# Order of small token-tile steps on VectorE and ScalarE, and of the gain multiply on GpSimd, in a two-layer encoder

### What is the reference?

```python
for i in range(2):
    h = rmsnorm(x, g[0])
    mix = windowed_gqa_sink(...) if i == 0 else diff_attention(...)
    o = concatenate([mix, memory_attention(...)]) @ w_out
    x = x + rmsnorm(o, g[1])                  # residual
    h = rmsnorm(x, g[2])
    if i == 0:
        f = (silu(h @ wg) * (h @ wu)) @ wd    # width 3584
    else:
        logits = h @ w_router
        top_v, top_e = top_k(logits, 2)
        gate = softmax(top_v)
        f = sum over the two experts e of gate[e] * swiglu_e(h)
    x = x + rmsnorm(f, g[3])
```

### What does the change do?

At the first place ScalarE makes all eight high blocks of the first tile ahead of the squares of the second, and VectorE both halves of the low parts ahead of the second tile's sum. Between the layers VectorE makes the first half of the low parts before the last of the four additions of the down projection. At the router VectorE makes the first half of the low parts ahead of the second tile's sum. There also the gain is multiplied first: GpSimd multiplies the residual rows `x_sb` by the gain as soon as each tile's residual is done, and ScalarE scales the product in place later. The load of the fifth gain row comes after these two multiplies.

```diff
@@ GpSimd
-            load_gain(4)
+
             pool.wait_ge(g_in[1], 32)
             for t in range(TT):
-                pool.wait_ge(rows_scaled, t + 1)
-                nc.gpsimd.tensor_tensor(tok[:, t, :], tok[:, t, :], g_row[:, 1, :], ALU.mult).then_inc(rows_done, 1)
+                pool.wait_ge(res_done, 2 * TT + t + 1)
+                nc.gpsimd.tensor_tensor(tok[:, t, :], x_sb[:, t, :], g_row[:, 1, :], ALU.mult).then_inc(rows_gained, 1)
+            load_gain(4)
@@ ScalarE
             cut(FFN_H + 1)
-            tile_his(0, 0, range(4))
+            tile_his(0, 0, range(KC))
             tile_squares(A_OUT[1], 1)
             root_of(1, 2)
-            tile_his(0, 0, range(4, KC))
             tile_his(0, 1, range(KC))
@@ ScalarE
             def scale_rows(t):
                 act.wait_ge(moe_scaled, t + 1)
-                nc.scalar.activation(tok[:, t, :], x_sb[:, t, :], ACT.Copy,
-                                     scale=moe_rstd[:, t:t + 1]).then_inc(rows_scaled, 1)
+                act.wait_ge(rows_gained, t + 1)
+                nc.scalar.activation(tok[:, t, :], tok[:, t, :], ACT.Copy,
+                                     scale=moe_rstd[:, t:t + 1]).then_inc(rows_done, 1)
@@ VectorE
             cut(FFN_H + 1)
+            tile_los(0, 0, 0)
+            tile_los(0, 0, 1)
             tile_sum(A_OUT[1], 1)
-            tile_los(0, 0, 0)
             tile_residual(A_OUT[1], 1)
-            tile_los(0, 0, 1)
@@ VectorE
-            add_down(NCH - 1, FFN_H + 41, {1: first_tile})
+            add_down(NCH - 1, FFN_H + 41, {1: first_tile, 2: lambda: tile_los(1, 0, 0)})
             dve.wait_ge(y_added, 4 * NCH + 1)
-            tile_los(1, 0, 0)
             y_gains(1, 1, y)
@@ VectorE
             cut(MOE_H + 1)
+            tile_los(2, 0, 0)
             tile_sum(B_OUT[1], 1)
-            tile_los(2, 0, 0)
             tile_residual(B_OUT[1], 1)
```

More of the change, by code:

```diff
@@ L286, in build_encoder @@
         ffn_scaled, b_scaled, moe_scaled = sem("ffn_scaled"), sem("b_scaled"), sem("moe_scaled")
-        rows_scaled = sem("rows_scaled")
+        rows_gained = sem("rows_gained")
         diag_set, scale_spread, scale_copied = sem("diag_set"), sem("scale_spread"), sem("scale_copied")
```

### What did one profiled run look like?

How to read it: one execution, slowest core, us unless ns; L and a number is a source line. 1 busy time by engine, 2 the same in 40 slices (tenths; PEclk the granted TensorE clock), 3 DMA queues, 4 the chain that set the end, 5 groups by cost and what they waited for, 6 DMA issues and landing times.

```text
span 1413.3 us, 17796 instructions
## 1 busy us (share of the span) xinstructions
PE 1354.4 (96%) x6909; PEld 1132.4 (80%) x6909; DVE 1154.9 (82%) x1071; ACT 981.1 (69%) x992; POOL 47.5 (3%) x66
## 2 busy tenths in 40 slices
PE   7969999999898879999999999999999999999996
PEld 7947888888696668888888888888888888888884
DVE  6466555555656578999999899999899999899997
ACT  6475534333636566888787778888788788788884
POOL 1040000000001110000000000000000000000000
PEclk9999999999999999999999999999999999999998
DMA  7604555455360537999999999999999999999991
GB/s 252 212 27 164 202 199 194 179 182 198 112 238 31 225 126 305 377 408 420 407 399 416 360 421 415 406 394 416 370 412 415 415 387 413 376 399 419 418 421 70
DMA packets 83697, 431.09 MB, mean 305 GB/s; under 512 B 6781, under 2 KB 9893, under 8 KB 40597
## 3 DMA queue, kind: packets, MB, share of 16 engines
q1 hardware_dynamic: 82644, 426.82, 76.6%
q0 software_dynamic: 960, 3.05, 0.7%
HBM read 428.53 MB, written 1.05 MB: 304 GB/s over the span
## 4 chain that ended last, share of the span: by engine, by line
PE 84%; DVE 9%; ACT 5%; issue 2%; DMA 0%; SPq 0%; DVEq 0%; ACTq 0%
PE bank L1794 19%; PE bank L1796 19%; PE bank L1795 19%; PE bank L2189 9%; PE bank L2190 9%; DVE w_lo L1090 5%; PE bank L2239 3%; ACT w_hi L636 2%; PE bank L2160 1%; PE bank L1944 1%; PE bank L2169 1%; PE bank L2232 1%; PE bank L1903 1%; ACT arena L743 1%; ACT arena L753 1%
## 5 line engine op out<-in xcount | busy, mean ns | idle before, releaser
L1090 DVE TENSOR_TENSOR w_lo<-raw,w_hi 128x2048 fp32r<-128x2048 f32 (+2 forms) x238 | 532.1, 2266 | 45.3 <-ACT w_hi L636 45.0
L636 ACT ACTIVATE w_hi<-raw 128x2048 fp32r<-128x2048 f32 (+2 forms) x238 | 446.4, 1902 | 123.6 <-PE bank L1796 123.2
L1090 DVE TENSOR_TENSOR w_lo<-arena,w_hi 128x2048 fp32r<-128x2048 f32 x168 | 378.7, 2284 | 15.7 <-ACT w_hi L636 15.5
L636 ACT ACTIVATE w_hi<-arena 128x2048 fp32r<-128x2048 f32 x168 | 318.0, 1916 | 50.3 <-PE bank L1796 50.0
L1794 PE MATMUL bank<-w_hi,act_hi 128*128 128x512 f32 (+1 forms) x792 | 311.6, 393 | 6.6 <-DVE act_lo L1211 4.1
L1796 PE MATMUL bank<-w_hi,act_lo 128*128 128x512 f32 (+1 forms) x792 | 306.5, 387 | 0.0
L1795 PE MATMUL bank<-w_lo,act_hi 128*128 128x512 f32 (+1 forms) x792 | 306.0, 386 | 0.0
L1794 PEld LDWEIGHTS bank<-w_hi,act_hi 128*128 128x128 f32 x792 | 150.2, 190 | 37.5 <-DVE act_lo L1211 5.0
L2189 PE MATMUL bank<-w_hi,act_hi 128*128 128x512 f32 x448 | 178.4, 398 | 0.0
L2190 PE MATMUL bank<-w_lo,act_hi 128*128 128x512 f32 x448 | 175.1, 391 | 0.0
L1796 PEld LDWEIGHTS bank<-w_hi,act_lo 128*128 128x128 f32 x792 | 150.0, 189 | 30.8
(11 more groups left out here) (248 smaller groups left out, 1408.5 us busy)
## 6 DMA issues: line engine op xcount, KB each, us to landing
arena<-in_moe_w_down_dram SPq DMA_DIRECT2D x58, 1024.0 KB, 8.2
raw<-in_moe_w_gate_dram SPq DMA_DIRECT2D x57, 1024.0 KB, 7.5
raw<-in_moe_w_up_dram SPq DMA_DIRECT2D x57, 1024.0 KB, 7.9
arena<-in_moe_w_gate_dram SPq DMA_DIRECT2D x55, 1024.0 KB, 7.7
arena<-in_moe_w_up_dram SPq DMA_DIRECT2D x55, 1024.0 KB, 7.7
raw<-in_moe_w_down_dram SPq DMA_DIRECT2D x54, 1024.0 KB, 8.0
raw<-in_ffn_w_gate_dram SPq DMA_DIRECT2D x14, 1024.0 KB, 5.6
raw<-in_ffn_w_up_dram SPq DMA_DIRECT2D x14, 1024.0 KB, 5.5
```

Source lines behind the costliest of these rows:

```text
L636: nc.scalar.activation(w_hi[:, ring, :, 0:width], src[:, :, 0:width], ACT.Copy).then_inc(cut_hi, 1)
L1090: nc.vector.tensor_tensor(w_lo[:, ring, :, 0:width], raw_at(h)[0][:, :, 0:width], w_hi[:, ring, :, 0:width].bitcast(F32), ALU.subtract).th ...
```

### What were the times without the change?

| what | value |
|---|---|
| median of three runs | 1415.86 us |
| profiled execution: its own time, its span | 1415.04 us, 1413.3 us |
| TensorE, VectorE, ScalarE, GpSimd busy | 96%, 82%, 69%, 3% of the span |
| mean granted TensorE clock | 0.989 of full |
| chain that ended last | PE 84%, DVE 9%, ACT 5%, issue 2% |
| VectorE's cut of a weight slice (L1090) ahead of the second tile at the router | starts 497.05 us, takes 2.29 us |
| VectorE's sum for the second tile at the router (L1191) | starts 500.91 us |
| residual of the second tile at the router (L1180) | starts 503.12 us, takes 1.28 us |
| residual of the second tile between the layers (L1180) | 375.82 us, 1.28 us; then a weight cut, 377.02 us, 2.28 us |
| residual of the second tile before the dense part (L1180) | 133.16 us, 1.29 us; TensorE turns it at 135.24 us |
| rival for VectorE at the very end | L1176 (two inputs from SBUF): 1217 ns at the shortest of three, 1874 ns at 1404.58 us, GpSimd's multiply running from 1403.02 for 2.35 us |

### What was expected?

TensorE, busy 96% of the span, was taken to bound the kernel, so how early it gets work counts. 3.05 + 0.1 + 0.9 + 0.8 + 0.55 = 5.4 us gave 1410.5 us, range 1407.5 to 1413.5 us.

### Did it help?

About level: a run takes 0.36% less time than it did.

| | before | after |
|---|---|---|
| median of 8 runs | 1414.84 us | 1410.24 us |
| range | 1413.04 to 1416.28 us | 1407.53 to 1411.57 us |
| profiled execution: time, span | 1415.04, 1413.3 us | 1411.57, 1409.8 us |
| mean granted TensorE clock | 0.989 | 0.987 |

The ratio is 0.9964, with a 95% interval of 0.9953 to 0.9974: the change makes the kernel about 0.36% faster. The profiled execution of the changed kernel is the slowest of its eight, so its 3.5 us is less than the 4.6 us of the medians.

What follows compares the result with a forecast made beforehand.

Steps and rivals of the forecast that it cites:

- The main mechanism: Router: two tiny VectorE operations in the choice of experts no longer wait for GpSimd's multiplies to end; 3.05 us won.
- the clock: Ahead of the gather: shorter TensorE idle spares part of the half clock, 0.9 us of roughly 1.5 us lost there.
- The net term: Router, second tile: GpSimd's late multiply holds the sum, eating most of 1.1 us from moved low parts; net 0.1 us.
- The forecast's way to the other side: Router: GpSimd holds VectorE's weight cut 2.35 us, residual 1.1 us later, clock gives nothing; about 3.1 us won, 1412.7 us.
- The first two places: Before the dense part 0.8 us, limited by the second tile's residual; between the layers 0.55 us, limited by the weight cut.
- The experts' stage kept what reached it: Experts' stage: keeps the summed 5.4 us gain, since TensorE bounds it.

Runs made afterwards that it cites:

- A kernel with the same order up to the router: The changed kernel with GpSimd's two multiplies done a second time, into a buffer nobody reads; ratio 0.9988 (0.9979 to 0.9998).

### Why was the prediction right, and where its terms were off?

The forecast of 1410.5 us, faster by over 0.3%, met a measured 1410.24 us and a ratio of 0.9964 (0.9953 to 0.9974). The main mechanism came as forecast; one term, the clock, did not, and that the time fits so closely is in part luck.

**Main cause: the choice of experts was held by GpSimd, and is so no more.** The forecast said that two tiny VectorE operations with both inputs in SBUF ended only when GpSimd's multiplies ended, and priced this at 3.05 us. The profile after shows the same operations at 0.17 us instead of 1.29 and 2.10 us, so the term measured 3.05 us. With only the multiply moved the kernel took 1411.91 us against 1414.82 us before (ratio 0.9974, 0.9965 to 0.9983). With the whole change and the multiplies done a second time beside the choice, into a buffer nobody reads, the operations took 1.23 and 2.18 us again and the ratio went back from 0.9964 to 0.9988 (0.9979 to 0.9998). Its choice lasted 6.72 us until the first pick, where the change has 3.60 us. The Trainium skill, SBUF — State Buffer, section “SBUF: two separate sides”, calls the port pair shared by VectorE and GpSimd an exclusive lock for the whole instruction, taken by whichever starts first; for a VectorE operation with two SBUF inputs it holds against a GpSimd operation that reads SBUF. The trace agrees both ways: 2.10 us of a 0.17 us operation behind GpSimd, and a multiply of 4.34 instead of 2.36 us behind a weight cut of VectorE.

**GpSimd waits for the weight cut and then holds the second tile's sum.** The forecast had the multiply wait until 499.4 us and run to 501.75 us, and left a net 0.1 us for the earlier residual. The mechanism was right and the size off: the multiply ran until 501.55 us, the sum took 0.69 instead of 0.16 us, so 0.53 us was eaten. With the low parts moved alone and no hold there the residual started 1.04 us sooner, in the changed kernel 0.51 us sooner. The net term is 0.5 us. Of that move alone the time showed nothing (ratio 0.9996, 0.9987 to 1.0004). The forecast's way to the other side, GpSimd holding VectorE's weight cut, did not come: the cut began 0.19 us ahead of the multiply and took its usual 2.29 us. The 3.1 us given for that way add up, by its own terms, to 3.05 - 1.1 + 0.8 + 0.55 = 3.3 us.

**The clock at the gather: the step that missed.** The forecast counted 0.9 us spared because TensorE would idle less ahead of the gather. It did idle less (1.07 us before the positions were summed, against 4.12 us), and the granted clock was still half from 514 to 516 us and 0.63 until 518 us. From the start of the gather to the first product of the experts it took 4.64 us, before 4.70 us; from the first pick to that product 5.64 us in both: nothing was spared. With the router's part alone, and with the multiply alone, both with the first two places as before, the profiled execution had its half clock (0.50 from 512 to 514 us) ahead of the gather, and from pick to product it took 4.32 us. So the clock can give back 1.3 us here, more than was counted, but TensorE's shorter wait alone did not bring that about, and what does stays open.

**The first two places.** The forecast had 0.8 us before the dense part, limited by the second residual, and 0.55 us between the layers, limited by the weight cut behind the residual. Both waits came as said (0.39 us for the first residual, 1.44 and 1.20 us between the layers). Ahead of the dense part TensorE's turn of the second tile came 1.11 us earlier; once the kernels' offset of 0.05 us is taken off, this place gave 1.06 us, since the residual ended at 134.07 us and not at 134.3 us. Between the layers the lead grew from 1.03 us at 365 us to 1.70 us at 378 us, which makes 0.67 us. It did not stay so: a half clock (0.50 from 378 to 380 us, where before had 1.00) took it down to 0.20 us, and a wait for ScalarE that only the kernel before had (1.12 us at 388.98 us) brought it to 1.54 us, a net 0.50 us for this place. The forecast had neither step. Its sum also lets the lead pass through the attention; in the profiled execution it was lost there, to a clock of 0.62 from 438 to 442 us. A kernel with the same order up to the router kept its clock there at 1.00 in its profiled execution, and its lead of 1.7 us with it. With the first two places alone the ratio was 0.9989 (0.9977 to 1.0001): the right size, and not proven to be other than nothing.

**The sum.** By the traces it is 3.05 + 0.5 + 0 + 1.5 = 5.05 us, or 3.5 us where the attention's clock takes the lead back, as in the profiled pair. The experts' stage kept what reached it, as forecast: a lead of 3.57 us at its first product, and 3.5 us in the spans. The medians give 4.6 us. The forecast counted 5.4 us from the 1415.86 us of three runs, while eight runs of before have a median of 1414.84 us: a base 1.0 us too high and a gain 0.8 us too large nearly cancel in the time, which is luck. The gain itself came near because 0.9 us too much for the clock stood against 0.4 us too little for the second residual and 0.2 us too little for the first two places; that these offset each other is luck too.

### What carries over to other kernels?

A GpSimd operation of 2.35 us is not free because GpSimd is busy for 3% of the span only: look in the timeline for VectorE operations of odd length that end together with one of GpSimd, and put GpSimd's work where VectorE reads at most one tensor from SBUF. Moving it earlier moves the hold too, so ask what it meets there, and which of the two starts first. Here VectorE's weight cut of 2.29 us started first and made GpSimd wait, which cost VectorE nothing, and only 0.53 us fell on a chain of small steps. Low parts taken out from in front of a residual are worth only what the next wait leaves over.

### What did the runs show of the hardware that was not expected?

- Executions of one kernel differ by the granted clock, and by more than some of the effects studied: with the first two places alone 1409.87 to 1410.01 us at a mean clock of 0.992, and 1415.64 to 1415.70 us at 0.986.
- In the changed kernel the granted clock was half (1.2 GHz) from 514 us on, behind a stretch in which TensorE was busy 1.91 and 1.02 us of two windows of 2 us and its longest wait shown was 1.07 us. Before, the half clock at the gather came behind an idle time of 4.12 us, and I had expected the shorter wait to spare it.
- A held operation takes as long as GpSimd's multiply still runs, however small it is: a sum of one element for each partition started 0.67 us ahead of the multiply's end and took 0.69 us, and an operation on 16 elements started 2.15 us ahead of it and took 2.18 us; alone they take 0.16 and 0.17 us.
- VectorE operations with at most one input in SBUF kept their usual time beside the multiply: four low parts 1.13 us, and in the kernel before a reduction of 16 elements at 510.99 us 0.17 us.
